# A second DMA queue for the second weight matrix of a streamed mixture of experts

### What is the reference?

```
logits = xt @ w_router + b_router
top_val, top_idx = top_k(logits, 4);  gates = softmax(top_val) scattered over the 32 experts
for e in range(32):
    gu   = xt @ w1[e] + b1[e]                      # w1[e] is 1024 x 2048: 8 MB
    gate = minimum(gu[:, :1024], 7);  up = clip(gu[:, 1024:], -7, 7)
    act  = (up + 1) * (gate * sigmoid(1.702 * gate))
    out += gates[:, e:e + 1] * (act @ w2[e] + b2[e])   # w2[e] is 1024 x 1024: 4 MB
```

### What was edited?

ACT issues the fetches of w2 for the next pass, in two transfers of 2 MB in every pass, on its own DMA queue: the first half when the gate columns are written and slot 4 is free, the second after `gated_high`, when slot 5 is free. `rest` on SP fetches only the second half of w1. The fetch of w2 for pass 0 stays on SP, and POOL no longer raises slot 5's semaphore.

```diff
             def rest(p, e, wide):
-                for s in (2, 4) if wide else (2, 3, 4, 5):
+                for s in (2,) if wide else (2, 3):
                     if wide:
-                        src = w1_v[col(e), 1] if s == 2 else w2_whole[col(e)]
+                        src = w1_v[col(e), 1]
                         dst = ring[:, s:s + 2, :]
                         sp.wait_ge(slot_free[s + 1], p)
                     else:
-                        src = w1_part(col(e), s) if s < 4 else w2_v[col(e), s - 4]
+                        src = w1_part(col(e), s)
                         dst = ring[:, s, :]
...
                 for first, p in ((w_in_slot, 2 * i + 1), (w_in_odd, 2 * i + 2)):
-                    for s in (2, 4):
-                        pool.wait_ge(w_in_slot[s], 16 * (p + 1))
-                        pool.sem_inc(w_in_slot[s + 1], 16)
+                    pool.wait_ge(w_in_slot[2], 16 * (p + 1))
+                    pool.sem_inc(w_in_slot[3], 16)
...
                 act.wait_ge(giveT_ready, e + 2)
+                following = expert_of(act, e + 1)
+                act.wait_ge(slot_free[4], e + 1)
+                act.dma_start(ring[:, 4, :], w2_v[col(following), 0].rearrange("e p n -> p (e n)"))\
+                    .then_inc(w_in_slot[4], 16)
                 act.wait_ge(slot_free[5], e + 1)
                 gated_high(y_high)
+                act.dma_start(ring[:, 5, :], w2_v[col(following), 1].rearrange("e p n -> p (e n)"))\
+                    .then_inc(w_in_slot[5], 16)
```

More of the change, by code:

```diff
@@ L359, in encoder_kernel @@
         w2_v = w2[0].rearrange("e (p h c) n -> e h p (c n)", h=2, c=4)
-        w2_whole = w2[0].rearrange("e (p q) n -> e p (q n)", q=KT)
         w1_t = ring[:, 0:4, :].rearrange("p s (k n) -> p (s k) n", k=2)
```

### What does the profiler show before the change?

The page is one execution under the profiler, slowest core; times in us unless marked ns, Lnnn a source line. Parts: engine busy times, 40 slices in busy tenths (PEclk is TensorE's granted clock), DMA queues, the critical chain, the costliest instruction groups (busy, mean ns, idle before and its releaser), DMA issues.

```text
span 1106.7 us, 14025 instructions
## 1 busy us (share of the span) xinstructions
PE 1052.3 (95%) x5312; PEld 435.0 (39%) x5313; DVE 393.9 (36%) x697; ACT 238.7 (22%) x473; POOL 15.7 (1%) x29
## 2 busy tenths in 40 slices
PE   8989999999999999999999999999999999999996
PEld 7766454333333333333333333333333333333332
DVE  7693347222322223333333332332232232222226
ACT  3233303222111222222222222221121122211212
POOL 1003000000000000000000000000000000000000
PEclk9989899999999999999999999999999999999998
DMA  9750237999999999999999999999999999999992
GB/s 323 280 229 1 85 155 309 431 427 428 428 430 429 428 428 433 432 429 433 433 432 431 430 433 432 432 429 432 433 431 433 428 435 431 432 433 423 427 427 90
DMA packets 28556, 421.82 MB, mean 381 GB/s; under 512 B 5325, under 2 KB 5965, under 8 KB 11546
## 3 DMA queue, kind: packets, MB, share of 16 engines
q1 hardware_dynamic: 28346, 420.93, 90.0%
q10 hardware_dynamic: 192, 0.66, 0.2%
HBM read 420.11 MB, written 1.46 MB: 381 GB/s over the span
## 4 chain that ended last, share of the span: by engine, by line
PE 55%; DMA 34%; DVE 9%; ACT 1%; issue 1%; SPq 0%; DVEq 0%; ACTq 0%
DMA ring<-in_w_dram 33%; PE ps L916 29%; PE ps L942 10%; PE ps L644 4%; PE ps L761 3%; PE ps L979 2%; DVE area L1644 2%; PE ps L895 1%; DVE area L1622 1%; DVE area L1625 1%; DVE area L1618 1%; DVE area L1619 1%; PE ps L623 1%; PE ps L906 1%; PE ps L708 1%
## 5 line engine op out<-in xcount | busy, mean ns | idle before, releaser
L916 PE MATMUL ps<-ring,area 128*64 128x512 f32 x1536 | 341.0, 594 | 15.8 <-DMA ring<-in_w_dram 15.8
L942 PE MATMUL ps<-ring,area 128*64 128x512 f32 x992 | 224.9, 595 | 0.0
L916 PEld LDWEIGHTS ps<-ring,area 128*64 128x64 f32 x1536 | 107.2, 137 | 225.8 <-issue 190.8
L1644 DVE TENSOR_TENSOR area<-area,ps 128x1024 f32<-128x1024 f32 (+1 forms) x96 | 116.5, 1214 | 55.5 <-PE ps L979 55.5
L1618 DVE TENSOR_SCALAR area<-ps 128x512 f32<-128x512 f32 x31 | 21.4, 692 | 272.5 <-PE ps L916 272.5
L916 PE MATMUL ps<-late,area 128*64 128x512 f32 x512 | 116.1, 595 | 0.0
L942 PEld LDWEIGHTS ps<-ring,area 128*64 128x64 f32 x992 | 67.5, 136 | 120.7 <-issue 118.3
L1259 ACT ACTIVATE area<-area 128x512 f32<-128x512 f32 x31 | 19.5, 630 | 404.6 <-DVE area L1618 404.6
L1610 DVE SCALAR_TENSOR_TENSOR y_sb<-ps,gcol,y_sb 64x512 fp32r<-64x512 f32 x62 | 46.5, 750 | 98.4 <-ACT y_sb L1220 98.0
L979 PE MATMUL ps<-y_sb,giveT 128*128 128x512 f32 x192 | 69.5, 444 | 11.8 <-DVE area L1644 11.8
L886 PE MATMUL ps<-area 128*64 128x512 bf16 x558 | 66.1, 382 | 0.0
(11 more groups left out here) (243 smaller groups left out, 672.9 us busy)
## 6 DMA issues: line engine op xcount, KB each, us to landing
ring<-in_w_dram SPq DMA_DIRECT2D x50, 4096.0 KB, 21.8
ring<-in_w_dram SPq DMA_DIRECT2D x60, 2048.0 KB, 16.6
late<-in_w_dram SPq DMA_DIRECT2D x10, 4096.0 KB, 26.8
late<-in_w_dram SPq DMA_DIRECT2D x12, 2048.0 KB, 15.4
area<-in_w_o_dram SPq DMA_DIRECT2D x1, 4096.0 KB, 13.3
area<-in_w_in_dram SPq DMA_DIRECT2D x1, 2560.0 KB, 16.2
area<-in_w_in_dram SPq DMA_DIRECT2D x1, 2336.0 KB, 9.5
area<-in_w_in_dram SPq DMA_DIRECT2D x1, 2048.0 KB, 20.6
```

Source lines behind the costliest of these rows:

```text
L916: last = mm(ps_gu[g * BLK:(g + 1) * BLK, c, :], x[:, spot(k), :], half_of(w, c, g), start=False, stop=(k == KT - 1))
L942: last = mm(ps_y[g * BLK:(g + 1) * BLK, :], hT[:, c, h, :], w2_t[:, h, c, g * 512:(g + 1) * 512], start=False, stop=(h == 1 and c == 3))
L1644: v.tensor_tensor(acc, acc, src[0:n, :, :], ALU.add).then_inc(done, 1)
```

### How long did it take before?

| what | value |
|---|---|
| median of three runs | 1110.06 us (1108.12 to 1111.93) |
| the profiled execution | 1108.53 us |
| its span in the profile | 1106.7 us |
| PE, DVE, ACT, POOL busy | 95%, 36%, 22%, 1% |
| granted PE clock, mean | 0.991 |
| read from HBM | 420.11 MB, 381 GB/s over the span |

### Did it help?

The kernel now needs 1.1% more time.

The changed kernel takes 1120.8 us (median of four runs, 1119.37 to 1125.02) against 1110.0 for the kernel before: a ratio of 1.0107, with a 95% interval of 1.0091 to 1.0123. The forecast was 1119 us in a range of 1104 to 1133. The profiled execution is the slowest of the four, 1125.02 us with a span of 1123.1, so its excess of 16.4 us over the span before is larger than the median's 10.8. Lines have moved: L914 is what was L916, L940 was L942, L1218 was L1220.

What follows compares the result with a forecast made beforehand. Bound by bytes: a weight stream near 430 GB/s plus PE's tail. ACT's issues 0, shorter rows +1.8, order of arrival +8 sum to +9.8 us on 1108.53, 1118.3; the runs' median is 1.5 higher, so 1119, range 1104 to 1133.

Steps and rivals of the forecast that it cites:

- the starved rival: Wide passes: turns by row give w2 a third, landing 3 to 4 us late, waits at L942; 1114 to 1138, chance 0.18.
- the prediction's own signs: Forecast: waits up some 8 us, last pass's last w1 quarter near stream's end; starved: waits at L942; faster: 435 GB/s or more.
- ACT's issues cost nothing: ACT's loads and issues of w2 fit its idle time: 0 us; load taken as 0.8, an issue 0.39.
- Shorter rows, +1.8 us: Twenty wide passes: w2 rows of 16 KB instead of 32 run at 428 instead of 432 GB/s; bounds 0 to 2.
- "The engines are never without work at any of these points": At the moved w2 and w1 issues the DMA engines stay busy, so earlier issues only reorder bytes: no gain.
- Order of arrival, +8 us: Last pass: w2 shares the stream with w1, whose last quarter lands last, at the stream's end; bounds 0 to 9.8; case chance 0.44.
- a clause: Last pass: a late PE issues its w2 later too, leaving w1 some of the stream; so 8 instead of 9.3.
- its two ends: Starved rival in the wide passes: 1118 with w2 late, or 1138 if SP is served first and engines idle 1 us per pass.
- no difference: Engines serve mostly what was issued first, w1 keeps its lead, only rows count: 1107 to 1113 us, chance 0.20.
- faster: A second queue fills about 11 ns of gap per row, shortening the stream by 8.2 to 12.3 us: 1098 to 1107, chance 0.18.

Runs made afterwards that it cites:

- e_sp_halves: Kernel before, with w2 in two 2 MB transfers in the wide passes too, still on SP's queue: 1110.95 us, 1.0013.
- e_wide_ordered: p_wide_on_act, but SP holds the next pass's first half of w1 until this pass's first half of w2 has landed: 1111.67 us, 1.0020.
- p_last_on_act: Kernel before, with w2 on ACT's queue in only the last three passes (29 to 31): 1116.44 us, 1.0061.
- p_wide_on_sp: Changed kernel with w2 of the wide passes on SP again, so ACT fetches it only in passes 1 to 8 and 29 to 31: 1119.52 us, 1.0091.
- the three kernels above: The changed kernel, it with w2 rows of 8 KB (1142.01 us), and it with 16 KB rows on both queues (1121.4 us); packets 85/82, 60/64, 145/146.
- p_wide_on_act: Kernel before, with w2 on ACT's queue in only the wide passes 9 to 28: 1119.89 us, 1.0094.
- p_last_on_sp: Changed kernel with w2 of the last three passes (29 to 31) fetched by SP again, behind w1: 1120.64 us, 1.0094.
- the kernel with rows of 16 KB: Changed kernel with w1 in 2 MB transfers in all passes, so both queues have 16 KB rows: 1121.4 us, 1.0102.
- the version at 1111.67 us: The same kernel as e_wide_ordered: 1111.67 us, 1.0020.

### Why was the prediction right, point by point?

The time came out near the forecast, and the cause, order, is the forecast's; but that the two numbers lie so close is luck. The forecast's 8 us were worked out for the last pass, where nothing of the kind happens, and the starved rival, whose waits at the second product did happen, had the same 1118 us for the profiled execution. By the prediction's own signs the run shows the rival's (waits at the second product, L942 there) beside the forecast's rise of the waits, 16.3 to 23.6 us where about 8 more was expected.

*ACT's issues cost nothing: right.* From the gate columns to the issue it took 0.78 us where 0.8 was taken for the load, the issue 0.35 where 0.39 was, and the scalings did not move against PE.

*Shorter rows, +1.8 us: right,* measured at 1.4 by e_sp_halves.

*"The engines are never without work at any of these points": wrong.* This step let the stream's end move by the rows alone. It moved by 7.9 us in the profiled execution. One hole is at the very start: SP's two w1 transfers of pass 1 run out near 202.5 us, and ACT issues w2's first half only when the gate columns are written; the two rows from 202.5 lose (430 - 249) / 430 x 2.5 + (430 - 328) / 430 x 2.5 = 1.6 us. Others follow PE's long waits: a PE that waits for w2 frees no slot of w1, and SP, whose issues come 28.0 us apart in passes without a wait, issues at 742.23 and next at 776.32; there the stream thins; the two rows from 771 us lose 1.7 us by the same sum, after the wait that ended at 755. The forecast had idle engines only in its rival.

*Order of arrival, +8 us: right in kind, wrong in place, and in size by luck.* The kind is shown by e_wide_ordered, which gives back 8 us with the same queues and rows. That PE is 8.5 us further behind when the stream ends is the size of the forecast and not its sum: the place that it named, the last pass with w1 landing last, does not occur. The step that failed there is the time of ACT's issues. The forecast let them fall at 1060.3 and 1064 us as in the timeline before, with 5.1 MB of w1 left; PE ran 17.6 us late, ACT issued at 1077.90 and 1080.15, queue q1 had 0.95 MB left, and w1 was through before 1082, ahead of 3.44 MB of w2. The forecast had this in a clause, as the reason for 8 in place of 9.3. In the changed kernel w2 is late in the wide passes, as the rival with 0.18 had it, at L940, by up to 4.8 us where 3 to 4 was worked out. Of its two ends the milder came true, for which its sum was 1118 in the profiled execution's terms. Only where the wide passes keep w2 on SP and the last ones do not (p_last_on_act, p_wide_on_sp) does a long wait for w1 appear near the end, and then in pass 29, not 31.

The Trainium skill, DMA: Bandwidth & Descriptors, section Queues, rings and completion order, says that an engine goes round its queues a packet at a time; the equal packet counts of the three kernels above agree, with the profile's packet, one row, as the turn. Its section Issuing engines are not separate DMA queues, that queues of different issuers interleave on the same engines, agrees too: the second queue added no bytes per second over the whole stream.

*Not in the forecast at all: the clock.* The slow matmuls were priced nowhere. PE's losses, waits and slow matmuls together, grew from 16.3 to 34.1 us, by 17.8 for an excess of 16.4, and 10.5 of these are slow matmuls. So in PE's account the wrong order costs the changed kernel more by what follows a long wait than by more waiting, and so it is between p_wide_on_act and e_wide_ordered. What the clock is worth by itself stays open: no run holds it up with the order wrong and the rows as they are. Against a fixed price: p_last_on_sp takes the same time with 4.9 us of slow matmuls and 25.1 us of waits, and the four executions of the kernel with rows of 16 KB have mean granted clocks from 0.984 to 0.991 and times that do not follow them.

*The parts do not add up:* the wide passes cost 10, the start and the last passes together 10, the last alone 7, the start alone 6, all together 11. That waits replace one another, since the stream gains on PE whenever PE waits, is argued and not shown; and two of the partial kernels carry a hole in the stream at the hand-over, p_wide_on_act a wait. How much each part is worth inside the whole change is left open.

*The other rivals:* no difference failed, since the engines served both queues in equal numbers of packets; faster failed, since the rate over 895 us fell from 430 to 427 GB/s.

### What carries over to other kernels?

When one queue already keeps the DMA engines busy, its order is a schedule: here a second queue added no bytes, gave away the order, and the queue with the longer rows got the larger share. Before moving a transfer to another queue, write down when each piece is used and what it will share the engines with; if a second queue is needed, restore the order by waiting for a landing, as the version at 1111.67 us does, which is still 0.2% slower than one queue. A loss of this kind need not show at the end: look for fewer and longer waits of PE, slow matmuls and dents in the GB/s line after them, and how much work is left when the stream ends.

### What did the runs show of the hardware that was not expected?

The granted clock of PE fell to 0.51 (1.2 GHz) in the stretch from 520 to 525 us after PE had waited 3.27 us, and the sixteen matmuls took 6.57 us instead of 3.65; after the wait of 1.65 us they took 3.65. The length of the wait alone does not settle it: 5.35 us after a wait of 2.03 in the changed kernel, 3.65 after one of 2.42 with rows of 16 KB on both queues. In the kernel before, with waits of up to 1.0 us, no group of them is slower.

ACT's issue of the second fetch, at 525.72 us, lies within the first of the two scalings that stand ahead of it in the program (525.58 to 526.26), and before the second began at 526.29: this issue did not wait for the arithmetic ahead of it on its engine to end.

With w2's rows at 8 KB its queue took 64 packets beside 60 of 32 KB from 618 to 624 us, and so 20.8% of the engines' time beside 76.3%: the two queues shared by packets here too, down to a fifth for the short rows.
